# Cached key pages of six samples fetched in one batch into the normed input's place

### Which function is being tuned?

```python
DEPTH, SEQ, DEC_BATCH, DEC_SEQ, PAST_LEN, PAGE_SIZE = 2, 256, 8, 4, 256, 128
ATT_HEADS, ATT_HEAD_DIM = 4, 128

for l in range(DEPTH):
    ...
    past_k = cache_att_k[l][page_table].reshape(dbsz, past_len, ATT_HEADS, ATT_HEAD_DIM)
    past_v = cache_att_v[l][page_table].reshape(dbsz, past_len, ATT_HEADS, ATT_HEAD_DIM)
    hs, ns_pool, ns_conv, sk, sv = decoder_layer(hs, past_len, state_pool[l], state_conv[l], past_k, past_v,
                                                 cache_mem_k[l], cache_mem_v[l], p)

def decoder_layer(x, pos0, pool_buf, conv_buf, past_k, past_v, mk, mv, p):
    x = x + 0.5 * swiglu_ffn(rms_norm(x, p['ln_ffn1']), p['w_ffn1_in'], p['w_ffn1_out'])
    y, ... = mixer_groups(rms_norm(x, p['ln_mix']), pos0, pool_buf, conv_buf, past_k, past_v, p)
    x = x + y                       # pool, convolution and attention
    x = x + memory_attend(rms_norm(x, p['ln_cross']), mk, mv, p)
    x = x + 0.5 * swiglu_ffn(rms_norm(x, p['ln_ffn2']), p['w_ffn2_in'], p['w_ffn2_out'])
```

### What does the change do?

Six of the eight samples' key pages get places of their own: four in the memory of the normed input (`h_at`, free once the input projection is done) and two in the old key buffers once samples 0 and 1 are turned. ScalarE issues all six fetches in a row behind the release of sample 1's bank. In every later step it hands the bank back first and then issues the fetch of the values of sample b - 2, so values 0 to 5 come from ScalarE and 6 and 7 from GpSimd. Page numbers are now read inside `load_pages`, just before the issues. The tiles that lay in the normed input's place move elsewhere.

```diff
-        conv_sq = at("conv_sq", [2, T], F32, hh0 + 16 * T)
-        conv_act = at("conv_act", [2, T], F32, hh0 + 24 * T)
-        sprobs = at("att_sample_probs", [PAST + TS], F32, hl0 + 6144)
...
+        att_pages = at("att_pages", [4, PAGES, ATT_W], F32, h_at)
+        sprobs = at("att_sample_probs", [PAST + TS], F32, h_at + 16 * PAGES * ATT_W)
...
+        def page_tile(b, values):
+
+            if values:
+                return att_pages[:, b] if b < 4 else att_kv[:, b % 2] if b < 6 else att_v2[:, b % 2]
+            return att_pages[:, b - 2] if 2 <= b < 6 else att_kv[:, b % 2]
...
         def page_numbers(eng, n):
 
             return [eng.value_load(pages[0:1, i:i + 1], min_val=0, max_val=a["cache_att_k"].shape[1] - 1)
                     for i in range((n % SAMPLES) * PAGES, (n % SAMPLES + 1) * PAGES)]
 
-        def load_pages(eng, L, n, numbers):
-
-            cache = a["cache_att_k"] if n < SAMPLES else a["cache_att_v"]
-            tile = (att_v2 if kv_slot(n) >= 2 else att_kv)[:, n % 2]
-            for c, which in enumerate(numbers):
+        def load_pages(eng, L, b, values=False):
+
+            cache = a["cache_att_v"] if values else a["cache_att_k"]
+            tile = page_tile(b, values)
+            for c, which in enumerate(page_numbers(eng, b)):
                 eng.dma_start(tile[:, c, :], cache[L, bass.ds(which, 1), :, :, :].rearrange("o p h d -> p (o h d)")
-                              ).then_inc(kv_sem(False, n), 16)
+                              ).then_inc(page_sem(b, values), 16)
...
# GpSimd
-                for b in (2, 3, 6, 7):
-                    numbers = page_numbers(pool, b)
-                    if b < 4:
-                        pool.wait_ge(score_done, L * (2 * SAMPLES) + SAMPLES)
-                    else:
-                        pool.wait_ge(v_used, L * (2 * SAMPLES) + b - 4 + 1)
-                    pool.sem_inc(pool_passed, 1)
-                    load_pages(pool, L, SAMPLES + b, numbers)
+                pool.wait_ge(score_done, L * (2 * SAMPLES) + SAMPLES)
+                pool.sem_inc(pool_passed, 1)
+                for b in (6, 7):
+                    load_pages(pool, L, b, True)
...
# ScalarE
                 def att_keys(b):
 
                     t = TURNS["att_k"][b]
-                    act.wait_ge(pages_landed, 16)
-                    numbers = page_numbers(act, b + 2)
                     if b >= 2:
                         act.wait_ge(score_done, L * 16 + b - 1)
                         act.sem_inc(act_passed, 1)
                     act.wait_ge(acc_ready, passed(L, 0, t))
                     act.sem_inc(act_passed, 1)
                     copy(att_kt[:, b % 2, :, :].rearrange("p h c -> p (h c)"), G[:, t % 2, :, :].rearrange("p e c -> p (e c)")).then_inc(kt_whole, 1)
-                    load_pages(act, L, b + 2, numbers)
                     act.drain()
                     act.wait_ge(acc_free, passed(L, 0, t - 1))
                     act.sem_inc(acc_free, 1)
+                    if b == 1:
+                        for later in range(2, SAMPLES):
+                            load_pages(act, L, later)
+                    elif b >= 2:
+                        load_pages(act, L, b - 2, True)
...
-                for b in (4, 5):
-                    numbers = page_numbers(act, b)
-                    act.wait_ge(v_used, L * (2 * SAMPLES) + b - 4 + 1)
-                    act.sem_inc(act_passed, 1)
-                    load_pages(act, L, SAMPLES + b, numbers)
                 act.wait_ge(ln_out, L + 1)
                 for c in range(2):
                     last = act.activation(conv_act[:, c, :], conv_acc[:, c, :], ACT.Silu, bias=par(L, "conv_ln_b", c))
```

More of the change, by code:

```diff
@@ L187, in trunk_kernel @@
         cq_rms = at("cq_rms", [T], F32, hh0)
-        conv_sq = at("conv_sq", [2, T], F32, hh0 + 16 * T)
-        conv_act = at("conv_act", [2, T], F32, hh0 + 24 * T)
-        sprobs = at("att_sample_probs", [PAST + TS], F32, hl0 + 6144)
-        new_probs_t = at("att_new_probs_t", [ROWS], F32, hl0 + 6144 + 4 * (PAST + TS))
+        att_pages = at("att_pages", [4, PAGES, ATT_W], F32, h_at)
+        sprobs = at("att_sample_probs", [PAST + TS], F32, h_at + 16 * PAGES * ATT_W)
+        new_probs_t = at("att_new_probs_t", [ROWS], F32, h_at + 16 * PAGES * ATT_W + 4 * (PAST + TS))
         cx_probs = at("cx_probs", [HEADS, 512], F32, hl0)
@@ L206, in trunk_kernel @@
         gate_up = at("gate_up", [2, T], F32, mix_tmp_at)
-        mix_tmp = at("mix_tmp", [2, T], F32, mix_tmp_at)
+        conv_sq = at("conv_sq", [2, T], F32, mix_tmp_at)
         norm_r = sb("norm_r", [T])
@@ L215, in trunk_kernel @@
         conv_gate = at("conv_gate", [2, T], F32, kv_at + 8192 + 8 * T)
+        conv_act = at("conv_act", [2, T], F32, kv_at + 8192)
         conv_acc = at("conv_acc", [2, T], F32, kv_at + 8192 + 16 * T)
@@ L289, in trunk_kernel @@
         conv_new_done = sem("conv_new_done")
-        act_landed = [sem(f"act_landed{i}") for i in range(2)]
+        page_landed = [sem(f"page_landed{b}") for b in range(SAMPLES)]
+        first_keys_landed = [sem(f"first_keys_landed{b}") for b in range(2)]
+        last_values_landed = [sem(f"last_values_landed{b}") for b in (6, 7)]
         s_rows_out = sem("s_rows_out")
@@ L459, in kv_slot, with mem_value, page_sem, page_value @@
             return n % 2 + (2 if n >= SAMPLES and n % 4 >= 2 else 0)
[L461 to L474, removed]
+        def mem_value(L, n):
+            slots = [kv_slot(i) for i in range(2 * SAMPLES)]
+            return 16 * (L * slots.count(kv_slot(n)) + slots[:n + 1].count(kv_slot(n)))
+        def page_sem(b, values):
+            return first_keys_landed[b] if b < 2 and not values else last_values_landed[b - 6] if b >= 6 and values else page_landed[b]
+        def page_value(L, b, values):
+            per_layer = 2 if 2 <= b < 6 else 1
+            return 16 * PAGES * (L * per_layer + 1 + (per_layer == 2 and values))
+        def page_tile(b, values):
+            if values:
+                return att_pages[:, b] if b < 4 else att_kv[:, b % 2] if b < 6 else att_v2[:, b % 2]
+            return att_pages[:, b - 2] if 2 <= b < 6 else att_kv[:, b % 2]
         def page_numbers(eng, n):
@@ L640, in _ @@
                 for n in range(2):
-                    load_pages(pool, L, n, page_numbers(pool, n))
+                    load_pages(pool, L, n)
                 pool.wait_ge(pool_in, L + 1)
@@ L818, in prompt_exp @@
                                        accum_out=sm(24 + 2 * h + c)).then_inc(p_exp, 1)
+                act.wait_ge(pages_landed, 16)
                 for n in range(9):
@@ L1620, in att_turned @@
                     pair = take(L, TURNS["att_k"][b])
-                    pe.wait_ge(kv_sem(False, b), kv_value(L, False, b))
+                    pe.wait_ge(page_sem(b, False), page_value(L, b, False))
+                    tile = page_tile(b, False)
                     for hd in range(HEADS):
@@ L1624, in att_turned @@
                             col = 256 * (hd % 2) + P * c
-                            ins = turn(pair[:, hd // 2, col:col + P], att_kv[:, b % 2, c, hd * P:(hd + 1) * P])
+                            ins = turn(pair[:, hd // 2, col:col + P], tile[:, c, hd * P:(hd + 1) * P])
                     ins.then_inc(acc_ready, 1)
@@ L1751, in att_values @@
                 def att_values(b):
-                    n = SAMPLES + b
-                    tile = att_v2 if b % 4 >= 2 else att_kv
-                    pe.wait_ge(kv_sem(False, n), kv_value(L, False, n))
+                    tile = page_tile(b, True)
+                    pe.wait_ge(page_sem(b, True), page_value(L, b, True))
                     for c in range(PAGES):
                         for hd in range(HEADS):
-                            ins = mm(M[head_rows(hd), OUTS, 0:DH], diag[:, c, b * HEADS + hd, :], tile[:, b % 2, c, hd * DH:(hd + 1) * DH],
+                            ins = mm(M[head_rows(hd), OUTS, 0:DH], diag[:, c, b * HEADS + hd, :], tile[:, c, hd * DH:(hd + 1) * DH],
                                      False, b == SAMPLES - 1 and c == PAGES - 1, skip_group_check=True)
@@ L1819, in mem_keys @@
                 def mem_keys(b):
-                    pe.wait_ge(kv_sem(True, b), kv_value(L, True, b))
+                    pe.wait_ge(kv_landed[kv_slot(b)], mem_value(L, b))
                     for half in range(2):
@@ L1842, in mem_values @@
                     tile = mem_v2 if b % 4 >= 2 else mem_kv
-                    pe.wait_ge(kv_sem(True, n), kv_value(L, True, n))
+                    pe.wait_ge(kv_landed[kv_slot(n)], mem_value(L, n))
                     for c in range(2):
```

### What did one profiled run look like?

The page is one execution under the profiler, slowest core; times in us unless marked ns, Lnnn a source line. Parts: engine busy times, 40 slices in busy tenths (PEclk is TensorE's granted clock), DMA queues, the critical chain, the costliest instruction groups (busy, mean ns, idle before and its releaser), DMA issues. The chain is left out here.

```text
span 1472.5 us, 28008 instructions
## 1 busy us (share of the span) xinstructions
PE 1412.2 (96%) x10902; PEld 1334.5 (91%) x10902; DVE 944.6 (64%) x1351; ACT 600.3 (41%) x854; POOL 124.8 (8%) x167
## 2 busy tenths in 40 slices
PE   5999999979999999999999999999799999999998
PEld 5999999867977799999999999998588779999998
DVE  5766656986756567665466664489766565766643
ACT  4333433434553343333343333352545433433332
POOL 3000000262000110000000000005310110000000
PEclk9999999989999999999999999999999999999999
DMA  9666445447467676654465654554464776555552
GB/s 262 172 171 166 162 158 172 139 128 258 149 233 277 229 194 171 171 169 159 133 172 167 171 171 158 161 168 142 138 244 162 268 257 205 161 159 161 162 178 91
DMA packets 298889, 263.95 MB, mean 179 GB/s; under 512 B 7286, under 2 KB 268916, under 8 KB 298774
## 3 DMA queue, kind: packets, MB, share of 16 engines
q1 hardware_dynamic: 279058, 203.28, 45.9%
q0 software_dynamic: 13776, 48.97, 9.4%
q10 hardware_dynamic: 5972, 10.54, 2.3%
HBM read 254.80 MB, written 8.56 MB: 179 GB/s over the span
## 5 line engine op out<-in xcount | busy, mean ns | idle before, releaser
L968 DVE TENSOR_TENSOR w_lo<-raw_weights,w_hi 128x1024 fp32r<-128x1024 f32 (+2 forms) x404 | 451.1, 1160 | 135.3 <-ACT w_hi L711 133.8
L1463 PE MATMUL pairs<-h_hi,w_hi 128*128 128x288 f32 x1760 | 520.7, 296 | 13.5 <-DVE h_lo L971 6.5
L1463 PE MATMUL pairs<-h_lo,w_hi 128*128 128x288 f32 x1760 | 521.8, 296 | 0.0
L1463 PE MATMUL pairs<-h_hi,w_lo 128*128 128x288 f32 x1760 | 519.5, 295 | 0.0
L711 ACT ACTIVATE w_hi<-raw_weights 128x1024 fp32r<-128x1024 f32 (+2 forms) x404 | 383.3, 999 | 276.4 <-PE pairs L1463 253.3
L1463 PEld LDWEIGHTS pairs<-h_hi,w_hi 128*128 128x128 f32 x1760 | 332.1, 189 | 17.7 <-issue 10.0
L1463 PEld LDWEIGHTS pairs<-h_lo,w_hi 128*128 128x128 f32 x1760 | 331.6, 188 | 0.6
L1463 PEld LDWEIGHTS pairs<-h_hi,w_lo 128*128 128x128 f32 x1760 | 331.5, 188 | 0.0
L1463 PE MATMUL pairs<-g_lo,w_hi 128*128 128x288 f32 x704 | 208.2, 296 | 0.0
L1463 PE MATMUL pairs<-g_hi,w_hi 128*128 128x288 f32 x704 | 208.0, 296 | 0.0
L1463 PE MATMUL pairs<-g_hi,w_lo 128*128 128x288 f32 x704 | 207.0, 294 | 0.0
(11 more groups left out here) (276 smaller groups left out, 1512.9 us busy)
## 6 DMA issues: line engine op xcount, KB each, us to landing
raw_weights<-in_w_ffn_in SPq DMA_DIRECT2D x176, 512.0 KB
raw_weights<-in_w_ffn_out SPq DMA_DIRECT2D x32, 1024.0 KB
raw_weights<-in_w_in SPq DMA_DIRECT2D x18, 1024.0 KB
mem_kv<-in_cache_mem_k POOLq DMA_DIRECT2D x16, 1024.0 KB, 5.4
raw_weights<-in_w_ckv SPq DMA_DIRECT2D x16, 1024.0 KB
raw_weights<-in_w_ffn_out SPq DMA_DIRECT2D x16, 768.0 KB
raw_weights<-in_w_out SPq DMA_DIRECT2D x8, 1024.0 KB
raw_weights<-in_w_cq SPq DMA_DIRECT2D x8, 1024.0 KB
```

The costliest lines, as they stand in the source:

```text
L968: return dve.tensor_tensor(out, in0, in1, op)
L1463: return pe.matmul(out, lhsT, rhs, start=start, stop=stop, **kw)
```

### What were the times without the change?

| what | before |
|---|---|
| time, median of 3 runs | 1477.71 us |
| profiled execution, span from first to last instruction | 1472.5 us |
| TensorE busy | 1412.2 us (96%) |
| VectorE busy | 944.6 us (64%) |
| ScalarE busy | 600.3 us (41%) |
| GpSimd busy | 124.8 us (8%) |
| DMA, mean over the span | 179 GB/s |

### Faster or slower?

The kernel now needs 1.8% more time.

The changed kernel takes 1503.8 us (median of 4 runs, 1500.55 to 1508.5), against 1478.58 us before (median of 4). The ratio is 1.0183, with a 95% interval of 1.0161 to 1.0205: slower by 1.8%, or about 25 us. The profiled execution spans 1498.8 us instead of 1472.5 us. One execution of the kernel with the value fetches on SyncE took 1751.28 us at a granted clock of 0.75, against 1486 to 1489 us in its four others, and enters no median or ratio here.

The account below looks back on a forecast made before the run. The prediction took TensorE (96% busy) to bound the kernel. Added delays of 12.5 us in the first layer and about 13 us in the second gave 1477.7 + 25.5, about 1503 us; it predicted 1502 us, range 1488 to 1512.

Parts of the forecast that it names:

- The price of a fetch: On ScalarE's queue, two page-number reads and two issues per sample's fetch: 2.19 us, of which 1.3 us are register reads.
- The batch: Six key fetches in a row on ScalarE behind sample 1's release: 13.1 us, to 319.7, making sample 2's copy 5 us late.
- The waits that the change could remove: TensorE's waits for key pages in the sample attention: 1.56 and 1.25 us in the first layer, roughly 2.5 us per layer.
- The wait put down to ScalarE's queue: TensorE's 2.80 us before the prompt scores: the release follows VectorE's freeing of the preceding bank, so moving issues cannot shorten it.
- The issues taken out behind the pool copy: On ScalarE: removing these issues gives nothing back, as VectorE's layer norm ends later.
- The sum: Delay in the sample attention: 5.0 + 7.5 = 12.5 us in the first layer, about 13 us in the second.
- The rival named in the prediction: ScalarE's queue runs through register reads while the engine is idle, only page waits vanish: about 1472 us; chance of faster 0.07.

### Why was the prediction right?

The prediction was 1502 us, with 1488 to 1512 as its range; 1503.8 us was measured.

**The main cause.** The change put twelve page fetches per layer onto ScalarE's instruction queue at places where nothing else of ScalarE runs, each with two reads of page numbers and two issues, about 2.2 us. Six of the twelve stand in a row behind the release of sample 1's bank and six behind the drains of the later key copies, and TensorE waits for those copies. The kernel before had ten on that queue, most of them under a running copy or a wait. With both sets moved to the idle SyncE queue and the pages' places kept, the kernel took 1475.39 us, 0.2% under the kernel before (1477.7 us). With the fetches kept on ScalarE and only the register reads moved under its idle waits, it took 1481.86 us. So the queue time is the loss, and the reads are most of it.

The stretch in which these fetches stand, from ScalarE's copy of sample 1's keys to the samples' softmax, bears this out in every kernel (both layers together, one profile each; the times are medians against the kernel before, timed beside them):

| kernel | stretch, us | against before | time against before |
|---|---|---|---|
| before | 62.1 | | |
| changed | 89.4 | +27.3 | +25.2 |
| key batch on SyncE | 76.9 | +14.8 | +18.2 |
| value fetches on SyncE | 68.8 | +6.7 | +9.5 |
| both on SyncE | 58.1 | -4.0 | -2.3 |
| reads moved earlier | 67.9 | +5.7 | +4.2 |

TensorE's listed waits for ScalarE's key copies do not rank the kernels so: 18.7 us in the changed one, 8.6 with the batch on SyncE and 13.1 with the value fetches there. Part of the delay stands in the list under other releasers: VectorE's `att_probs` (L387) has 5.1 us in the changed kernel.

**The price of a fetch** was read from two fetches that stood back to back in the old trace: 2.19 us each. In the changed kernel the gaps behind the six later copies are 2.24 to 2.53 us in the first layer. The batch was put at 13.1 us; it came to 14.0 us in the first layer, from the first read at 306.4 to the end of the last issue at 320.44, with one issue of 1311 ns among others of about 344, and to 13.1 us in the second (1041.9 to 1054.97). Sample 2's copy was forecast at 319.7 and came at 320.66.

**The waits that the change could remove** were put at 2.5 us per layer, those for key pages alone; the trace before lists 2.8 us in the first layer and 1.4 in the second. They are gone in the changed kernel, and they were indeed small: with all fetches off ScalarE the whole gain over the kernel before is 2.3 us (1477.7 to 1475.39).

**The wait put down to ScalarE's queue** before the prompt scores, 2.80 us, was said not to move, because the bank is handed back only after VectorE has freed the bank before it. It is 2.80 us in the changed kernel's first layer as well, and also where ScalarE fetches no page at all. VectorE's copy out of the bank before (`v_t`) ends at 306.48 before and 306.32 after, and TensorE starts 0.19 us later each time. A releaser's name in the list is the last link and not always the slow one.

**The issues taken out behind the pool copy** were said to give nothing back. In the changed kernel ScalarE reaches the convolution's activation early and idles 4.15 us until VectorE's layer norm ends; from the samples' softmax to that activation it takes 11.4 us, as before.

**The sum** was 12.5 us for the first layer, 5.0 until sample 2's copy and 7.5 from there to the samples' softmax, and 13 us for the second. At the softmax the first layer is 14.5 us late (334.69 to 349.21), 6.0 and 8.5. The second adds 12.6 us of its own (1057.61 to 1083.85, less the 13.65 us that it entered with), 4.0 and 8.5. The first layer's 6.0 has the slow issue in it. The 8.5 has gaps a little longer than the bare fetch. ScalarE is idle for 15.5 us of that stretch in the first layer. The six gaps behind its copies are 14.1 us of it, where 13.1 was forecast; the other 1.4 us are as forecast. Without a fetch, in the kernel with the value fetches on SyncE, the gap behind sample 2's copy is still 0.16 us.

TensorE's clock was not in the estimate. These are the windows of the two kernels from sample 2's copy to the softmax (us, busy time of PE, PEld, DVE, ACT and POOL with counts, granted clock, DMA share, GB/s). Before:

```profile
314.60:334.70 20.10, 15.68 (x134) 10.62 (x127) 15.24 (x37) 13.24 (x27) 6.20 (x9) 0.83 0.51 158
```

After:

```profile
320.60:349.20 28.60, 18.80 (x120) 12.04 (x120) 9.87 (x28) 13.00 (x26) 0.45 (x2) 0.59 0.37 113
```

The granted clock is 0.59 instead of 0.83, and TensorE is busy 3.1 us longer, although its window holds 14 matmuls fewer (it had turned sample 3's keys ahead of it). Little of that lies on ScalarE's path. The one gap that is TensorE's alone, before sample 6's copy, is 1.44 us instead of 0.88.

Further on, time came back that was not in the estimate either. From the convolution's activation to ScalarE's copy of the pointwise product it takes 3.64 us (360.61 to 364.25) instead of 5.33 (346.10 to 351.43); TensorE's product in it takes 2.21 us instead of 3.90, and the granted clock of the stretch is 1.00 instead of 0.68. In the second layer it is 3.64 us instead of 4.90. So the first layer leaves the attention 12.8 us late (351.43 to 364.25) and the second adds 11.3 us (1073.93 to 1098.89, less 13.65). The remaining 2.2 of the 26.3 us in span arise outside these stretches. About 0.8 us come between the two attentions, and their cause stays open. The other 1.3 us lie in the last 33 us of the kernel, where TensorE is busy 27.3 us instead of 26.0 at a granted clock of 0.93 instead of 0.97. That the total came within 2 us of the forecast is therefore partly luck: 2.9 us came back, and 3.8 came on top, 1.6 up to the two softmaxes and 2.2 outside the attentions.

**The rival named in the prediction,** that the queue would run through the reads while ScalarE is idle, at about 1472 us, did not happen in the change as made, because each read stands behind a drain. It does happen where the reads are put ahead of the wait: that kernel took 1481.86 us, and with no fetch on ScalarE at all it was 1475.39.

### What carries over to other kernels?

Before moving a fetch with a looked-up address, price it on the issuing queue, reads and issues together, from two that stand back to back in the trace, and look at what that queue must do next. "Release first, then issue" only helps if the issue was holding up the release. Here the issues had run under the copy (sample 1's issues from 303.46 to 304.37, its copy from 303.32 to 304.34), and putting them behind its drain exposed them. If an engine's queue is idle in the stretch (SyncE's was, with both weight slots full), fetches can move there: here that brought 1503.8 us to 1475.39. Where they must stay, reading the page numbers ahead of a wait recovers most of the price (1481.86 us).

The Trainium skill, on the page "DMA: Bandwidth & Descriptors", section "Issuing engines are not separate DMA queues", says that several issuing engines save only the sequencer's time to initiate a DMA, which is usually small against the DMA itself. Here the queue's time was the whole matter: 2.2 us per fetch, 1.3 of them the reads of its page numbers, against a median of 3.1 us from issue to landing for the batch's key pages, and moving it to SyncE changed the time by 2%.

### What did the runs show of the hardware?

With the key batch on SyncE the DMA engines moved 290 GB/s for 10 us, and TensorE waited for no page of keys or values. One of the sixteen issues of key pages into the new places took 1311 ns in the changed kernel, where the median is 344; one of 1122 ns stands among the sixteen of value pages before, and the cause is not seen.

TensorE's clock after a gap is hard to foresee from the gap alone. Ahead of the pointwise product of the convolution it sat idle 2.65 or 2.66 us in both layers of all six kernels. In five of these twelve places, both of the changed kernel among them, the granted clock from the activation to the copy was 1.00, the full 2.4 GHz. In the other seven, both of the kernel before among them, it was 0.68 to 0.76, a mean between its two levels (1.2 and 2.4 GHz), and the stretch took 4.6 to 5.3 us instead of 3.64. In the first layer of these two kernels the ten microseconds ahead were at 1.00 in both (334.7 to 344.8 and 349.2 to 359.3 us). The traffic does not part them either: the slow places had 145 to 408 GB/s, the fast ones 213.
